# Second layer's attention pair by pair, with seven memory units between softmax steps

**Profiler page.** The page is one execution under the profiler, slowest core; times in us unless marked ns, Lnnn a source line. Parts: engine busy times, 40 slices in busy tenths (PEclk is TensorE's granted clock), DMA queues, the critical chain, the costliest instruction groups (busy, mean ns, idle before and its releaser), DMA issues.

```text
span 1957.0 us, 32685 instructions
## 1 busy us (share of the span) xinstructions
PE 1866.6 (95%) x12867; PEld 1713.2 (88%) x12867; DVE 1361.7 (70%) x1762; ACT 1010.1 (52%) x1190; POOL 5.1 (0%) x31
## 2 busy tenths in 40 slices
PE   6988999999998999999999999999999999899998
PEld 6988889999985689989999998999989998789997
DVE  6968678887667488877666666666756667657665
ACT  5734455565453465656445545444544445545443
POOL 1000000000000000000000000000000000000000
PEclk8999999999997799999999999999999999999999
DMA  6633145555531045555555454555646555225552
GB/s 187 189 108 109 65 151 188 177 202 187 175 130 65 29 157 177 177 191 173 193 193 172 153 179 164 178 187 186 192 138 199 184 177 171 85 87 195 182 181 86
DMA packets 237634, 309.09 MB, mean 158 GB/s; under 512 B 8186, under 2 KB 213752, under 8 KB 237560
## 3 DMA queue, kind: packets, MB, share of 16 engines
q1 hardware_dynamic: 236520, 308.03, 47.6%
q10 hardware_dynamic: 1040, 0.03, 0.0%
HBM read 306.99 MB, written 1.05 MB: 157 GB/s over the span
## 4 chain that ended last, share of the span: by engine, by line
PE 77%; DVE 12%; issue 6%; ACT 4%; DVEq 0%; DMA 0%; SPq 0%; ACTq 0%
PE ps L595 19%; PE ps L597 10%; PE ps L622 8%; PE ps L624 8%; PE ps L625 8%; PE ps L574 6%; PE ps L576 6%; PE ps L575 6%; DVE weights_lo L1659 2%; ACT weights_hi L1087 1%; DVE scratch L1798 1%; DVE scratch L1709 1%; ACT scratch L1210 1%; DVE scratch L1705 1%; PE ps L848 1%
## 5 line engine op out<-in xcount | busy, mean ns | idle before, releaser
L1659 DVE TENSOR_TENSOR weights_lo<-raw_weights,weights_hi 128x2048 fp32r<-128x2048 f32 x290 | 663.7, 2289 | 263.0 <-ACT weights_hi L1087 262.5
L595 PE MATMUL ps<-normed,weights_hi 128*128 128x512 f32 x2112 | 749.2, 399 | 3.3 <-DVE normed L1742 2.4
L1087 ACT ACTIVATE weights_hi<-raw_weights 128x2048 fp32r<-128x2048 f32 x290 | 551.8, 1905 | 256.1 <-PE ps L576 126.1
L597 PE MATMUL ps<-normed,weights_lo 128*128 128x256 f32 x2112 | 593.0, 281 | 0.0
L595 PEld LDWEIGHTS ps<-normed,weights_hi 128*128 128x128 f32 x2112 | 396.9, 188 | 98.7 <-DVE weights_lo L1659 2.7
L622 PE MATMUL ps<-down_in_hi,weights_hi 128*128 128x256 f32 x1440 | 411.8, 286 | 16.7 <-DVE down_in_lo L1833 6.9
L624 PE MATMUL ps<-down_in_lo,weights_hi 128*128 128x256 f32 x1440 | 410.6, 285 | 0.0
L625 PE MATMUL ps<-down_in_hi,weights_lo 128*128 128x256 f32 x1440 | 410.3, 285 | 0.0
L597 PEld LDWEIGHTS ps<-normed,weights_lo 128*128 128x128 f32 x2112 | 399.2, 189 | 0.1
L574 PE MATMUL ps<-normed,weights_hi 128*128 128x256 f32 x1088 | 318.4, 293 | 12.2 <-DVE normed L1742 8.8
L576 PE MATMUL ps<-normed,weights_lo 128*128 128x256 f32 x1088 | 309.9, 285 | 0.0
(11 more groups left out here) (239 smaller groups left out, 1369.5 us busy)
## 6 DMA issues: line engine op xcount, KB each, us to landing
raw_weights<-in_ffn_w_gate_up_dram SPq DMA_DIRECT2D x88, 1024.0 KB, 5.1
raw_weights<-in_ffn_up_w_dram SPq DMA_DIRECT2D x44, 1024.0 KB, 5.1
raw_weights<-in_ffn_w_down_dram SPq DMA_DIRECT2D x44, 1024.0 KB, 4.9
raw_weights<-in_ffn_down_w_dram SPq DMA_DIRECT2D x22, 1024.0 KB, 5.0
raw_weights<-in_ssd_in_w_dram SPq DMA_DIRECT2D x20, 1024.0 KB, 5.3
raw_weights<-in_a_w_in_dram SPq DMA_DIRECT2D x14, 1024.0 KB, 5.0
raw_weights<-in_attn_in_w_dram SPq DMA_DIRECT2D x12, 1024.0 KB, 5.1
raw_weights<-in_ssd_out_w_dram SPq DMA_DIRECT2D x8, 1024.0 KB, 4.9
```

What stands on the lines that cost most here:

```text
L595: mm(ps[:, b + a, :], wh[:, k, a * P:(a + 1) * P], h[:, k, :, :].rearrange("p c t -> p (c t)"), start=(k == 0), stop=False, skip_group_che ...
L597: last = mm(ps[:, b + a, 0:T], wl[:, k, a * P:(a + 1) * P], h_hi[:, k, :], start=False, stop=(k == DK - 1), skip_group_check=True)
L1087: f(w_hi[:, s, :], raw[:, s, :], ACT.Copy).then_inc(hi_split.sem, hi_split.plus())
L1659: tt(w_lo[:, s, :], raw[:, s, :], f32(w_hi[:, s, :]), ALU.subtract).then_inc(lo_split.sem, lo_split.plus())
```

**Old kernel.**

| what | value |
|---|---|
| median of three runs | 1960.27 us |
| the profiled execution's own time | 1959.16 us |
| span of its trace | 1957.0 us |
| TensorE busy, share of the span | 95% |
| VectorE busy | 70% |
| ScalarE busy | 52% |
| mean granted TensorE clock | 0.973 |
| first product of the first memory unit starts | 533.96 us |
| last product of the output projection starts | 686.57 us |

**Reference program.**

```python
def diff_attention(xn, cos, sin, in_w, q_norm_g, k_norm_g, ..., subln_g, out_w, lambda_init):
    proj = xn @ in_w                                   # 1024 -> 3072
    q = proj[..., :D_MODEL].reshape(b, s, H, 2, HD)    # H = 8, HD = 64
    k = proj[..., D_MODEL:2 * D_MODEL].reshape(b, s, H, 2, HD)
    v = proj[..., 2 * D_MODEL:].reshape(b, s, H, ATTN_V_DIM)
    q = apply_partial_rope(rmsnorm(q, q_norm_g), cos, sin)
    k = apply_partial_rope(rmsnorm(k, k_norm_g), cos, sin)
...
        sc = jnp.einsum("bqhcd,bkhcd->bhcqk", qb, kc).astype(jnp.float32) * scale
        allowed = k_chunk[None, :] <= q_chunk[:, None]   # chunks of 64
        p = jax.nn.softmax(jnp.where(allowed, sc, -jnp.inf), axis=-1)
        attn = p[:, :, 0] - lam * p[:, :, 1]
        outs.append(jnp.einsum("bhqk,bkhe->bqhe", attn.astype(v.dtype), vc))
    o = rmsnorm(jnp.concatenate(outs, axis=1), subln_g) * (1.0 - lambda_init)
    return o.reshape(b, s, H * ATTN_V_DIM).astype(xn.dtype) @ out_w
...
    mem_n = rmsnorm_2(mem, mem_norm)
    mkv = mem_n @ mem_w_kv[l]                          # for two layers, 1024 -> 1024
```

**Change tried.** The norm, the swap product and the rotation of a q/k pair now follow its own projection unit at fixed distances: the sum of squares two units later, the swap product four later, on one PSUM bank each, with three rotating scratch buffers. The memory's norm statistics are made within the projection too. One memory unit stands ahead of the attention, between the transposes of the values; the other seven stand in halves between the softmax steps, in PSUM banks 4 and 5. The memory's transposes stand between the output projection's units. The attention scale is put into the query gain, and the mask becomes a product added onto the last 64 keys of each score block (for both halves of a head), so that the maximum is taken straight from PSUM. The norm of the heads is done two heads at a time.

```diff
 Z_WOVEN = 4
-KV_WOVEN = 3
+KV_WOVEN = 7
 A_WOVEN = 4
...
         key_row = [scr(5248, P), scr(5376, T)]
-        qk_sq = [scr(0, 8, T), scr(4096, 8, T)]
-        qk_rn = [scr(2048, 8, T), scr(4096, 8, T)]
-        qk_a, qk_b = scr(6144, 2, T), scr(6656, 2, T)
-        o_rs = [proj[:, 4 * i:4 * i + 4, :] for i in range(2)]
-        o_sq = [proj[:, 8 + 4 * i:12 + 4 * i, :] for i in range(2)]
+        qk_sq = [scr(2304 + 512 * i, 2, T) for i in range(3)]
+        qk_rn = [scr(3840 + 512 * i, 2, T) for i in range(3)]
+        mem_rstd = scr(5376, T)
+        qk_a, qk_b = proj[:, 34:36, :], proj[:, 36:38, :]
+        query_gain = cols[:, 12:13]
+        o_rs = [proj[:, 2 * i:2 * i + 2, :] for i in range(4)]
+        o_sq = [proj[:, 8 + 2 * i:10 + 2 * i, :] for i in range(4)]
         out_tok = scr(2304, TH, D)
...
             select(causal_mask[:, P:T], [[-1, P]], 0, 1, MASKED, ALU.is_ge)
-            fill(chunk_mask[0:64, P + 64:T], MASKED)
+            fill(chunk_mask[:, 0:64], 1.0)
+            fill(chunk_mask[:, P:P + 64], MASKED)
             for b in (0, 64):
...
-            def up_unit(first=False, ks=range(DK)):
+            def up_unit(first=False, ks=range(DK), b=None):
...
                 if ks[0] == 0:
                     pe.wait_ge(lo_split.sem, lo_split.next())
+                    if b is not None:
+                        pe.wait_ge(evacuated.sem, evacuated.value(-1))
                     evacuated.n += 1
...
                     for a in range(2):
-                        o = ps[:, 4 + s, a * T:(a + 1) * T]
+                        o = ps[:, 4 + s if b is None else b, a * T:(a + 1) * T]
                         hi, lo = wh[:, k, a * P:(a + 1) * P], wl[:, k, a * P:(a + 1) * P]
...
-            def woven(n):
+            def woven(n, bank_of=lambda j: None):
...
                     if t < 2 * n:
-                        up_unit(ks=range(t % 2 * DK // 2, (t % 2 + 1) * DK // 2))
+                        up_unit(ks=range(t % 2 * DK // 2, (t % 2 + 1) * DK // 2), b=bank_of(t // 2))
                 return step
...
-            def softmax_attention(kind, between=lambda n: None):
+            def softmax_attention(kind, between=lambda n: None, ready=lambda: None):
                 n_heads, q0, _, _ = attention(kind)
+                def late_keys(b, at, nk, row):
+                    return mm(ps[:, b, at + nk - 64:at + nk], chunk_mask[row:row + 1, 0:P],
+                              chunk_mask[row:row + 1, P:P + 64], start=False, stop=True, skip_group_check=True)
...
                     if kind == "diff":
-                        mm(ps[:, b, 0:nk], q[0:64, :], proj[0:64, 8 + h, 0:nk],
-                           start=True, stop=True).then_inc(first_scored.sem, first_scored.plus())
+                        mm(ps[:, b, 0:nk], q[0:64, :], proj[0:64, 8 + h, 0:nk], start=True, stop=False,
+                           skip_group_check=True)
+                        late_keys(b, 0, nk, 0).then_inc(first_scored.sem, first_scored.plus())
                         return
...
                         mm(ps[:, b, T:T + nk], proj[64:P, q0 + h, a * P:(a + 1) * P], proj[64:P, 8 + h, 0:nk],
-                           start=True, stop=True).then_inc(scored.sem, scored.plus())
+                           start=True, stop=False, skip_group_check=True)
+                        late_keys(b, T, nk, 64).then_inc(scored.sem, scored.plus())
...
                     scores_second(n)
+                ready()
                 for n in range(n_units):
...
+            def qk_sum(j):
+                pe.wait_ge(qk_squares.sem, qk_squares.next())
+                if j >= 2:
+                    pe.wait_ge(qk_logs.sem, qk_logs.next())
+                mm(ps[:, j % 2, :], half_ones[:], flat(qk_sq[j % 3]), start=True,
+                   stop=True).then_inc(qk_summed.sem, qk_summed.plus())
+            def qk_swap(j):
+                pe.wait_ge(qk_normed.sem, qk_normed.next())
+                if j >= 2:
+                    pe.wait_ge(qk_rotated.sem, qk_rotated.next())
+                mm(ps[:, 2 + j % 2, :], swap[:], flat(proj[:, 2 * j:2 * j + 2, :]),
+                   start=True, stop=True).then_inc(qk_swapped.sem, qk_swapped.plus())
+            def turn_value(b, first_bank):
+                for a in range(TH):
+                    turn_tiles(first_bank + a, [proj[:, 16 + 4 * b + h, a * P:(a + 1) * P] for h in range(4)])
             up_unit(first=True)
...
             turn_input(mem_flat.rearrange("p (a n) -> p a n", a=TH))
...
+            for n in range(2, 12):
+                up_unit()
+                if n == 2:
+                    pe.wait_ge(bank_free.sem, bank_free.next(4))
+                if n < 10:
+                    qk_sum(n - 2)
+                if n >= 4:
+                    qk_swap(n - 4)
+                if n == 10:
+                    norm_sum(mem_partial)
+            pe.wait_ge(qk_logs.sem, qk_logs.next(2))
+            pe.wait_ge(evacuated.sem, evacuated.value(-2))
+            turn_value(0, 0)
+            assert slot[0] == 1
+            up_unit(first=True)
+            pe.wait_ge(qk_rotated.sem, qk_rotated.next(2))
+            turn_value(1, 2)
+            def turn_memory(b, l, a):
+                turn_tiles(b, [proj[:, 32 + 4 * l + h, a * P:(a + 1) * P] for h in range(MEM_HEADS)])
+            def o_sum(i):
+                pe.wait_ge(o_squares.sem, o_squares.next())
+                mm(ps[:, 6, :], ones[:], flat(o_sq[i]), start=True, stop=True).then_inc(o_summed.sem, o_summed.plus())
+            kv_units = woven(KV_WOVEN, lambda j: 4 + j % 2)
+            def diff_step(t):
+                kv_units(t)
+                if t in (7, 11, 15):
+                    o_sum(t // 4 - 1)
+            pe.wait_ge(values_copied.sem, values_copied.next(2))
+            softmax_attention("diff", diff_step, lambda: pe.wait_ge(values_copied.sem, values_copied.next(2)))
+            down_unit(first=True)
+            o_sum(3)
             pe.wait_ge(evacuated.sem, evacuated.value())
...
+            turn_memory(4, 0, 0)
+            turn_memory(5, 0, 1)
+            down_unit()
+            down_unit()
+            pe.wait_ge(bank_free.sem, bank_free.next(2))
+            turn_memory(4, 1, 0)
+            turn_memory(5, 1, 1)
+            bank_free.n += 2
+            down_unit(last=True)
             ffn()
...
                         for j in range(2):
-                            last = f(p_buf[n % 2][:, j, 0:nk], s_buf[n % 2][:, j, 0:nk], ACT.Exp,
+                            last = f(p_buf[n % 2][:, j, 0:nk], ps[:, n % 3, j * T:j * T + nk], ACT.Exp,
                                      bias=t[:, 1, j:j + 1], accum_out=t[:, 2, j:j + 1])
...
             norm("norm_mix_g", DK)
...
+            def qk_square(j):
+                f(qk_sq[j % 3], proj[:, 2 * j:2 * j + 2, :], ACT.Square).then_inc(qk_squares.sem, qk_squares.plus())
+            def qk_root(j):
+                act.wait_ge(qk_summed.sem, qk_summed.next())
+                f(flat(qk_rn[j % 3]), ps[:, j % 2, :], ACT.Ln, bias=eps_col,
+                  scale=1.0 / ATT_HD).then_inc(qk_logs.sem, qk_logs.plus())
+                act.wait_ge(qk_logs.sem, qk_logs.value())
+                f(qk_rn[j % 3], qk_rn[j % 3], ACT.Exp, scale=-0.5).then_inc(qk_rstd.sem, qk_rstd.plus())
+            for n in range(11):
+                one_unit(late=skip)
+                if n == 2:
+                    act.wait_ge(trig_in.sem, trig_in.next())
+                    f(sin[:], scr(5632, T), ACT.Sin).then_inc(step.sem, step.plus())
+                    f(cos[:], scr(5632, T), ACT.Sin, scale=0.5).then_inc(half_sin.sem, half_sin.plus())
+                    logs_and_exps()
+                    act.wait_ge(lam_in.sem, lam_in.next(2))
+                    f(cols[:, 4:6], cols[:, 6:8], ACT.Exp).then_inc(lam_exp.sem, lam_exp.plus())
+                if 2 <= n < 10:
+                    qk_root(n - 2)
+                if n < 8:
+                    qk_square(n)
+                if n == 8:
+                    f(mem_squares, mem_raw[:], ACT.Square).then_inc(squares_made.sem, squares_made.plus())
+                if n == 10:
+                    act.wait_ge(stat_done.sem, stat_done.next())
+                    inverse_root(mem_rstd, ps[:, STAT, 0:T], 1.0 / D).then_inc(rstd_ready.sem, rstd_ready.plus())
             act.wait_ge(su_done.sem, su_done.next())
...
+            for k in range(DK):
+                f(h_hi[:, k, :], mem_raw[:, k, :], ACT.Copy,
+                  scale=vcol("mem_norm_2", k)).then_inc(h_hi_made.sem, h_hi_made.plus())
+            split_next()
+            skip(11, 0)
+            copy_values(TURNED_BEFORE_DIFF, False)
             kv_units = woven(KV_WOVEN, ahead=True)
...
             def o_square(i):
                 act.wait_ge(out_read.sem, out_read.value())
...
+                f(o_sq[i], proj[:, 24 + 2 * i:26 + 2 * i, :], ACT.Square).then_inc(o_squares.sem, o_squares.plus())
...
                 act.wait_ge(o_summed.sem, o_summed.next())
...
```

(165 more changed lines are left out.)

17 lines of the change are left out of this document (removed).

**Forecast.** TensorE, slowed by its lower clock rather than short of work, was taken as the bound. 53 us less ahead, 16 more in the attention and about zero behind gave 37 less; 7 off for waits left 30: 1930 us, range 1920 to 1946.

**Outcome.** The edit hardly moved the run time (-0.47%).

The changed kernel takes 1952.17 us (median of 5, 1950.36 to 1954.94) against 1961.45 us before, measured again beside it: a ratio of 0.9953 with a 95% interval of 0.9939 to 0.9966. It is 9.3 us faster, where 30 us were forecast, and outside the range of 1920 to 1946.

The account below looks back on a forecast made before the run.

Parts of the forecast that it names:

- TensorE was slow, not short of work, and half units between the softmax steps would cure that: Second layer's attention: 57.7 us for eight heads at clock near 0.63; woven steps should run like the later memory attention, clock 1.00.
- A head without its mask would take 3.3 us at the full clock: Attention: a head's two softmax steps, 6.6 us of TensorE at the lower clock, halved as an estimate for the full clock.
- The mask products would cost 0.3 us a head: Woven attention: late-key products, an estimate of 0.3 us within 9.4 us per head, for seven heads.
- Sixteen sums and swaps of 0.43 us: Ahead of the attention: 16 sums and swaps spread over the projection units, 6.9 us of TensorE in all.
- The stretch ahead of the attention: Sums and swaps, one unit, transposes and short waits make 17 us in place of 70: 53 us less.
- Last head, entry and exit in 8 us: Attention: the last head with entry and exit takes 8 us, beside 66 us for seven heads, 74 in place of 58.
- Behind the attention about zero: After the attention: 16 transposes move in, the last sum of squares hides behind a down unit; net about zero.
- VectorE would have room: Attention: vector work per head, less mask pass and negation, plus 2.3 us split and an evacuation, about 6 us, under 9.4.
- The path to a slower kernel: Softmax steps wait for their chain (5.4 us), then a half unit (2.9 us); attention some 130 us, end near 1984; slower 0.02.
- The 7 us taken off for unseen waits: Allowance of 7 us against the saving: trigonometry squeezed behind one unit, or a split delaying a softmax chain.
- the sum, 37 us saved: Whole stage: 53 us less ahead, 16 us more in the attention, about zero behind: 37 us less before the waits allowance.

**Why the prediction was right in its direction and wrong in its size.**

The main cause of the small gain: the change takes some 20 us of lost TensorE time out of the stage (it took 228.2 us before, and 207.7 us with the change but without mask products) and puts 13 us of new TensorE work in. The mask became 32 products on TensorE, the engine that sets the time. With these products left out, the changed kernel took 1938.9 us in place of 1952.17; with the mask back on VectorE and all else of the change kept, 1943.63 us; and the same mask products alone, put into the kernel before, made it 16.0 us slower (1977.07 against 1961.08). Between the first two of these runs the stage itself doesn't differ (207.7 and 207.8 us); why their whole times lie 4.7 us apart stays open.

Point by point, the forecast against what was measured:

- **TensorE was slow, not short of work, and half units between the softmax steps would cure that: right.** Time at the lower granted clock in the stage went from 54.6 to 20.5 us, and from 571 to 643 us TensorE is busy throughout at clock 1.00. With three units woven instead of seven, the time was back at that of before (1960.63 us) and 44.4 us of the stage ran at the lower clock. The work is the same in both, so the weaving of the other four units is worth 8.5 us, only by clock and waits.
- **A head without its mask would take 3.3 us at the full clock: slightly too short.** It was half of the 6.6 us at the lower clock. With the mask back on VectorE a woven head took 9.5 us, of which two half units are 5.8, so 3.7 us are left. The products of a head take 1.7 to 1.8 times as long at the lower clock, not twice (256 columns 1.15 us against 0.63). Over seven heads that is close to 3 us.
- **The mask products would cost 0.3 us a head: wrong, and the step that failed most.** They cost 1.44 us a head at the full clock, four of 0.36 us, and 13 us in all with those at the lower clock, against 2.1 us in the sum (seven heads): 11 us missing. The forecast gave no source for its 0.3 us, which is 0.075 us a product. In the trace a mask product starts its second record after 0.16 us, and 0.20 us more pass until the next product's first weight load: that distance, found in the woven steps only between products over different numbers of rows, is over half of its price and in no count of its 64 columns. The Trainium skill, "TensorE: Matmul & The Clock Gate", section "Why this matters for your kernels", says that a single product over 32 rows takes the same time as one over 128. No product here has 32 rows. For 64 rows the spacing was longer, with other neighbours: a 256-column FP32 product over 64 rows stood 0.63 us ahead of its successor, and one over 128 rows, in a later memory attention whose products all have 128 rows, 0.43 us.
- **Sixteen sums and swaps of 0.43 us: wrong by a factor of two.** In the chain one 512-column product shows as "0.86 PE ps L934 x2" (two records), and 0.43 is one record. Sixteen are 13.8 us, not 6.9. The stretch ahead of the attention fell from 143.0 to 96.5 us, by 46 where 53 were forecast, and these 7 us are the difference. The Trainium skill, "FP8 and Floating Point Precision", section "TensorE Precision Notes", says that true FP32 takes four passes through the array. An estimate from it, four times 512 columns at 2.4 GHz, is 0.85 us, and the trace's 0.86 us agrees; for the 64 columns of a mask product the same estimate is 0.11 us, and the trace has 0.36.
- **Last head, entry and exit in 8 us: too short.** From the first score to the first down product 97.4 us passed, of which seven heads of 10.9 us are 76.5, so 20.9 us are left. Of these 3.9 us stand for a piece before the first down product that the forecast counted with the stretch behind, and some 3 us are masks: 14 us in place of 8. At the entry TensorE waited 2.1 us for the last rotation; then the granted clock was 0.50 until 571.03, and the first scores, their masks and the first half unit ran through it. Five idle products in that wait gave 3.1 us back, with the low stretch at 10.2 us in place of 17.1. At the exit the first down inputs were split behind the roots and the square of the last heads. With these splits done during the last softmax steps the kernel took 1947.7 us, 4.5 us less; in its trace 2.2 us of this lie at the exit, and the rest where the lower clock was shorter or fell elsewhere.
- **Behind the attention about zero: 3.5 us too little.** The piece from the first down product to the next FFN grew from 23.6 to 27.1 us. It now holds 16 transposes (1.7 us) and a sum of 0.86 us, and its first unit took 7.2 us, where the last took 5.8, since the clock was low again from 652.95 to 656.36.
- **VectorE would have room: right.** It was busy 38.0 us of the 72 in the woven steps, and 45.9 of 65 with the mask back on it, with the stage no longer than without a mask. The path to a slower kernel, a softmax chain that each half unit waits for, isn't there: in the woven steps TensorE never sat idle. (By its own terms, 16 steps of 8.3 us and 53 us saved ahead, that path would have ended near 1982 us and not at the 1984 forecast for it.) The 7 us taken off for unseen waits were too few.

So the sum, 37 us saved, misses 11 us of mask products, 7 us of FP32 products counted at half, 3 us of the heads, 6 us of entry and exit, and 3.5 us behind the attention. Together that is 30 us, and it leaves the 7.1 us by which the stage became shorter. For the sums and swaps the price was that of one record in place of the two that each product leaves. The same slip would only halve the price of a mask product, and the forecast had about a fifth of it; where the 0.3 us came from stays open.

**What to carry to other kernels.**

Before work is moved onto the engine that sets the time, price one instruction of it by the spacing to its successor, in a row of the same type and about the same size and between neighbours of the kind that it will get, and not by its columns. Here a vector pass that cost the stage nothing (207.8 us with it, 207.7 us with no mask at all) was exchanged for 13 us of TensorE. Filling the waits of an engine gains what those waits and the lower clock cost, and no more: count that first, then take off every new instruction and the ends of the stretch, where there is nothing to fill with. After such a change look at its entry and exit; what stands between the last step and the next stage's first product is often only an order of small steps.

**What the runs showed of the hardware.**

- A product in full FP32 leaves two records on TensorE, each with a weight load of 0.18 to 0.19 us at the full clock. In a mask product the two loads start 0.11 us apart and overlap, so they are over in 0.29 us.
- The spacing of such a product at the full clock differed with its neighbours. Between products over another number of rows (1, 64, 128) the spacing was 0.63 us for 256 columns, 0.42 for 128 and 0.36 for 64, and 0.20 to 0.30 us of it passed between its last record's start and the next product's first load. In a row of products over 128 rows this distance was missing, and the spacing was 0.86 us for 512 columns, 0.43 for 256 and 0.22 for 128 (ten records of five idle products, one every 0.11 us). Whether the number of rows is the reason no run here tested.
- At the lower clock the 64-column product took 0.61 us, 1.7 times as long, and the 256-column one 1.15 us, 1.8 times.
- TensorE's clock fell after a wait of 2.1 us ahead of the attention (from 553.96), with TensorE busy again from 553.89, and stayed low for 17.1 us although it was busy 14.8 us of the 15 from 556 on. With fewer FP32 products in that stretch (the mask left out, or on VectorE) it stayed low for 10.2 us; but with the products unchanged there, and only the splits at the exit moved, it was low for 13.7 us, so the length varied with nothing changed ahead of it. The long low stretches of this stage, before and after, lie mostly where FP32 products follow one another with no unit between them; no run here separates this from the waits in the same stretches.
